# First expert stage, overflow loop: the place of TensorE's waits for the copies of the output banks

## What was changed

TensorE's waits for the two copies of an output move from the end of a loop turn to the point in front of the first output product of a turn, and its wait ahead of the loop for the last home item's copy is taken out. The two semaphores now start at 1 when the loop begins: VectorE raises one after that last home copy, ScalarE raises the other. So the counts that ScalarE waits for before the store are one higher.

```diff
--- before.py
+++ after.py
@@ -2936,6 +2936,9 @@
                     last.then_inc(over_used, 1)
 
                 def down_over(i, j):
+                    if j == 0:
+                        pe.wait_ge(over_y_by_v, i + 1)
+                        pe.wait_ge(over_y_by_a, i + 1)
                     unit = over_arrived(pe, i, 4 + j).rearrange("p (k n) -> p k n", k=2)
                     for b in range(2):
                         for ab in range(2):
@@ -2964,7 +2967,6 @@
                     pe.wait_ge(h_copied, at + 1)
                     for j in range(2):
                         down(at, j)
-                pe.wait_ge(y_copied, EXPERTS)
                 last = last_over(pe)
                 with pe.Fori(0, last + 1) as i:
                     pe.wait_ge(over_copied, i * 2 + 2)
@@ -2978,8 +2980,6 @@
                     pe.wait_ge(over_h_copied, i + 1)
                     for j in range(2):
                         down_over(i, j)
-                    pe.wait_ge(over_y_by_v, i + 1)
-                    pe.wait_ge(over_y_by_a, i + 1)
                 pe.wait_ge(over_row_loaded, last * 16 + 48)
                 pe.wait_ge(over_copied, last * 2 + 4)
                 for t in range(NT):
@@ -3032,6 +3032,7 @@
                     act.wait_ge(y_copied, at + 1)
                     for ab in range(2):
                         act.dma_start(rows[at * CAP:(at + 1) * CAP, ab * HALF:(ab + 1) * HALF], y[at % 2][lane(ab), 0:HALF]).then_inc(y_stored, 16)
+                act.nop().then_inc(over_y_by_a, 1)
                 last = last_over(act)
                 with act.Fori(0, last + 1) as i:
                     act.wait_ge(over_used, i * SLOTS + 3)
@@ -3040,8 +3041,8 @@
                     act.wait_ge(over_used, i * SLOTS + 6)
                     act.wait_ge(y_stored, i * 16 + 32 * EXPERTS)
                     act.copy(y[0][:, HALF:D], y_bank[1][:, :]).then_inc(over_y_by_a, 1)
-                    act.wait_ge(over_y_by_v, i + 1)
-                    act.wait_ge(over_y_by_a, i + 1)
+                    act.wait_ge(over_y_by_v, i + 2)
+                    act.wait_ge(over_y_by_a, i + 2)
                     act.dma_start(rows[bass.ds(i * P + OVER_AT, P), :], y[0]).then_inc(y_stored, 16)
                 act.wait_ge(y_stored, last * 16 + (32 * EXPERTS + 16))
                 act.nop().then_inc(all_stored, 1)
@@ -3096,6 +3097,8 @@
                         overflow_table()
                     if at == 4:
                         weight_pairs()
+                dve.wait_ge(y_copied, EXPERTS)
+                dve.nop().then_inc(over_y_by_v, 1)
                 last = last_over(dve)
                 with dve.Fori(0, last + 1) as i:
                     dve.wait_ge(over_silu, i + 1)
```

## The computation

```python
def moe(h, router_w, router_b, w_gate, w_up, w_down):
    t = h.reshape(-1, D_MODEL)
    scores = jax.nn.sigmoid((t @ router_w).astype(jnp.float32))
    ...
    combine = jnp.sum(jax.nn.one_hot(expert_idx, N_EXPERTS, dtype=jnp.float32) * wts[..., None], axis=1)

    def expert(acc, p):
        wg, wu, wd, gate_col = p
        y = (jax.nn.silu(t @ wg) * (t @ wu)) @ wd
        return acc + gate_col[:, None] * y, None

    out, _ = lax.scan(expert, jnp.zeros(t.shape, jnp.float32), (w_gate, w_up, w_down, combine.T))
    return out.reshape(shp).astype(h.dtype)
```

## The kernel as it stood

| what | value |
|---|---|
| time, median of 3 runs | 2649.55 us (2649.49 to 2649.79) |
| the profiled execution's own time | 2643.84 us |
| its span | 2642.0 us |
| granted TensorE clock, mean | 0.934 |
| PE busy | 2322.6 us (88%) |
| DVE busy | 975.9 us (37%) |
| ACT busy | 502.7 us (19%) |

### One profiled run, no edit

How to read it: one execution, slowest core, us unless ns; L and a number is a source line. 1 busy time by engine, 2 the same in 40 slices (tenths; PEclk the granted TensorE clock), 3 DMA queues, 4 the chain that set the end, 5 groups by cost and what they waited for, 6 DMA issues and landing times. The chain is left out here.

```text
span 2642.0 us, 32727 instructions
## 1 busy us (share of the span) xinstructions
PE 2322.6 (88%) x13421; PEld 1622.7 (61%) x13421; DVE 975.9 (37%) x1999; ACT 502.7 (19%) x970; POOL 70.2 (3%) x78
## 2 busy tenths in 40 slices
PE   7999978897999679999786988877968999879997
PEld 6887867786888534454774455533437567755554
DVE  1465134312000259995476221100021356233333
ACT  0132411101000020012321021000012566121111
POOL 0000022102000000000000001000010000000000
PEclk8999989998999889999797978999978999979998
DMA  7443462146542412564100327999952122379995
GB/s 248 143 136 103 141 225 99 49 144 248 199 151 79 158 37 82 185 207 149 48 1 32 143 112 299 393 400 410 334 208 80 64 81 80 158 288 393 402 393 222
DMA packets 239092, 483.70 MB, mean 183 GB/s; under 512 B 13235, under 2 KB 192485, under 8 KB 209637
## 3 DMA queue, kind: packets, MB, share of 16 engines
q1 hardware_dynamic: 218304, 439.33, 45.7%
q0 software_dynamic: 6480, 23.60, 2.3%
q10 hardware_dynamic: 14164, 18.76, 2.1%
HBM read 454.91 MB, written 26.74 MB: 182 GB/s over the span
## 5 line engine op out<-in xcount | busy, mean ns | idle before, releaser
L1817 PE MATMUL bank<-hn,weights 128*128 128x512 f32 x640 | 279.0, 596 | 7.4 <-PEq L189 7.4
L1817 PEld LDWEIGHTS bank<-hn,weights 128*128 128x128 f32 x640 | 121.4, 191 | 157.8 <-issue 157.7
L1890 DVE SCALAR_TENSOR_TENSOR conv_sum<-mixer_then_weights_ahead,vec,conv_sum 128x572 f32<-128x572 f32 x240 | 174.8, 808 | 0.0
L511 PE MATMUL bank<-u,weights 128*128 128x256 f32 x768 | 171.0, 380 | 0.9 <-PEq L189 0.9
L3388 PE MATMUL bank<-hn,weights 128*128 128x512 f32 (+1 forms) x512 | 169.2, 488 | 0.0
L511 PEld LDWEIGHTS bank<-u,weights 128*128 128x128 f32 x768 | 145.2, 190 | 24.7 <-issue 6.0
L1462 PE MATMUL bank<-u,weights 128*128 128x256 f32 x704 | 154.2, 383 | 3.7 <-PEq L189 3.7
L1462 PEld LDWEIGHTS bank<-u,weights 128*128 128x128 f32 x704 | 135.1, 192 | 22.6 <-issue 3.9
L3388 PEld LDWEIGHTS bank<-hn,weights 128*128 128x128 f32 x512 | 96.0, 190 | 65.3 <-issue 58.4
L3540 DVE SCALAR_TENSOR_TENSOR x_both<-bank,mod_later,x_both 128x256 f32<-128x256 f32 x144 | 63.1, 479 | 159.6 <-PE bank L2627 157.3
L2264 PE MATMUL bank<-mixer_then_weights_ahead,weights 128*128 128x512 f32 x256 | 111.7, 597 | 0.0
(11 more groups left out here) (560 smaller groups left out, 3377.1 us busy)
## 6 DMA issues: line engine op xcount, KB each, us to landing
weights<-in_mod_w SPq DMA_DIRECT2D x48, 1024.0 KB, 7.3
weights<-in_w_in SPq DMA_DIRECT2D x36, 1024.0 KB, 5.1
weights<-in_moe_w_gate SPq DMA_DIRECT2D x36, 1024.0 KB, 18.7
weights<-in_moe_w_up SPq DMA_DIRECT2D x36, 1024.0 KB, 19.7
weights<-in_moe_w_down SPq DMA_DIRECT2D x36, 1024.0 KB, 19.4
weights<-in_ab_w_in SPq DMA_DIRECT2D x20, 1024.0 KB, 5.2
mixer_then_weights_ahead<-in_moe_w_gate SPq DMA_DIRECT2D x20, 1024.0 KB, 30.1
mixer_then_weights_ahead<-in_moe_w_up SPq DMA_DIRECT2D x20, 1024.0 KB, 30.5
```

The source lines that it names most:

```text
L511: last = pe.matmul(bank(n), unit[:, k, m * P:(m + 1) * P], x(k), start=k == 0, stop=k == ktiles - 1)
L1817: last = pe.matmul(tile_bank(n)[:, :], unit[:, k, lane * P:(lane + 1) * P], hn[:, k, :], start=k == 0, stop=k == DC - 1)
L1890: ins = dve.scalar_tensor_tensor(s, x, w, s, ALU.mult, ALU.add)
```

## Measured

New time over old: 0.9972, so close to no change.

| kernel | median us | lowest to highest | runs |
|---|---|---|---|
| before | 2649.55 | 2643.53 to 2650.34 | 7 |
| changed | 2640.68 | 2639.32 to 2644.67 | 7 |

The ratio of the runs is 0.9972 with a 95% interval of 0.9961 to 0.9984, which on 2649.55 us is 7.4 us less (4.2 to 10.3). The medians are 8.9 us apart. Both are more than the forecast's 4.2 us, though the interval reaches down to it, and the median lies under the forecast range of 2642.9 to 2648.6.

A forecast was written before the change was run, and what follows sets the result against it. TensorE's matmuls were taken to bound the loop. Inner boundaries (2.5 to 4.4 us) and the entry (copy 0.7, load up to 1.2) were summed to 3.2 to 5.6, taken as 4.2: 2645.3 us, range 2642.9 to 2648.6.

The forecast's parts named there:

- The place of the gain: First expert stage's overflow loop: gaps of 4.4 us at three inner boundaries and 1.9 us before the first turn would shrink.
- all of it would reach the end: After the loop: last copies, store and gather follow the last product, so the whole 3.2 to 5.6 us shortens the kernel.
- the moved waits would be met: Before a turn's output products: the banks are needed again only after 16 us of gate, up and turning products.
- what stays at a boundary: Inner loop boundaries: the turn of the loop may stay, so each gives 0.8 to 1.5 us, three give 2.5 to 4.4.
- the turn of the loop: Inner boundary: 0.7 us from the copy's end to the next product, part semaphore and part branch, which may stay.
- the idle time of the row: First inner boundary: 1.51 us from the last output product's end to the next gate product's start.
- The entry: Before the first loop turn, a 1.9 us gap: the copy's 0.7 us surely goes, the count's load up to 1.2 us.
- the sum: Inner boundaries and entry together: 3.2 to 5.6 us less, of which 4.2 us was taken.
- weight loads are a whole turn ahead: In the loop: weight loads, first at 1853.44 for use at 1874.53, are early enough for an earlier product.
- The way to slower that was named: Tail and next stage: two more 20 us stretches at clock 0.81, gain lost, add 7.6 us, 2657.2 us; slower chance 0.05.

## Afterwards

### Why the forecast was too small

The forecast was 2645.3 us, 4.2 us less than before, with a sum of 3.2 to 5.6 us. It gave a chance of 0.22 to a gain of more than 0.2%. The kernel took 2640.68 us; the ratio gives 7.4 us less (0.28%), with an interval from 4.2 to 10.3.

**The place of the gain was right.** The forecast said that the stops at the loop's boundaries and at its entry would shrink and that all of it would reach the end. The main cause of the gain is that TensorE no longer stops at the loop's entry and at its three inner boundaries. In the two traces this is 6.88 us: 1.74 us at the entry, 1.67, 1.68 and 1.69 us at the boundaries and 0.10 us in the last turn. With the inner boundaries alone changed, the kernel took 5.8 us less (ratio 0.9978, interval 0.9967 to 0.9989). With the entry alone changed it took 2.6 us less (ratio 0.9990, interval 0.9978 to 1.0002). That the moved waits would be met long before the banks are written held too: the first turn's copy ends at 1874.54 and the next output product starts at 1889.76, and no idle time in the changed loop is put down to these copies. The gain left the stage whole: from the last copy to the first gather it is 3.84 us before and 3.83 us after.

**The step that failed: what stays at a boundary.** The forecast kept up to 0.7 us of each inner boundary back for the turn of the loop, because the first product came 0.7 us after the copy's end. Nothing stayed. In the changed kernel the weight loads pass the boundary at their plain spacing of 0.43 us (1872.69, 1873.12, 1873.55). TensorE's sequencer takes the branch while earlier products are still in the queue: its first branch starts at 1866.7, 6.9 us ahead of the product behind the boundary (1873.55). In the kernel before it starts at 1874.0, behind the copy's end at 1873.84. So the branch was on the path only because the wait had held it back until the queue was empty. The run with a wait for TensorE's own last product shows that part by itself: the period was 24.05 to 24.10 us against 23.18 without a wait and 24.87 with the waits for the copies. So 0.9 us of a boundary's 1.7 us are the emptying of the queue, the semaphore, the branch and the new start together, and 0.8 us are the copies. The Trainium skill tells the same, in "TensorE: Matmul & The Clock Gate", section "Step-by-step: what each phase is for": the sequencer goes on to the next instruction without waiting for the array to drain, and one product's drain overlaps the next one's fill. This trace agrees, with the even 0.43 us and the branch at 1866.7. For the branch alone, the Trainium skill has about 51 ns, or 108 ns with a compare, in "Advanced Engine Details and Errata", section "Control Flow Timing". The traces of the two kernels differ, and the measurement decides: the three branches back have rows of 207 to 242 ns, and only the last, which leaves the loop, has 76 ns.

**The second part of the same step: the idle time of the row was taken as a ceiling.** The forecast took 1.51 us, the idle time of the first boundary's row, as the most that could go. The period fell by 1.67 to 1.69 us. The row's idle time begins at the end of the last product, 0.59 us after its start; a queued product would have started 0.43 us after it. This is 0.16 us more, and with it the 1.51 us are the 1.67 measured. At the other two boundaries the idle time was 1.43 us; 0.16 us and the 0.09 us by which a group of 32 products is shorter without a stop ahead of it (13.90 instead of 13.99 us) make it the measured 1.68 and 1.69. The last turn gave 0.10 us in the same way, a term that the forecast did not have. The Trainium skill says in "Perfetto Trace Analysis", section "Tensor Engine Instruction (MATMUL, LD_WEIGHTS)", that the end of a product in the profile is estimated, and here the rows' starts give the better measure.

**The entry was in its range but on the upper side, and the sum left a part of it out.** The forecast had 0.7 us for sure for the copy and up to 1.2 us more for the load of the loop's count, so up to 1.9 us. The trace gave 1.74 us. But the sum's upper end, 5.6 us, is 4.4 and 1.2 us alone; with the copy's 0.7 us it would have been 6.3 us. (At the lower end, three times 0.8 us is 2.4, not 2.5 us.) Even 6.3 us is less than the 6.88 us of the trace. With only the order of the load and the wait exchanged, the idle time fell from 1.92 to 1.09 us, so the load with its register steps was 0.83 us of it; the other 0.91 us of the gain are the wait for the copy and the new start. What the forecast did not see is that the entry sits right behind a stretch in which weight transfers end TensorE's idle times. It said that weight loads are a whole turn ahead; that holds from the second turn on, but the first turn's second unit came late in two other executions. TensorE stood for it for 1.14 us with the entry alone changed and for 0.66 us with the wait for its own product. The entry's gain therefore differs from one execution to the next.

**The whole kernel.** With the 6.9 us of the trace the forecast would have been 2642.7 us, which lies inside the interval that the ratio gives (2639.2 to 2645.3). The distance from there to the median of 2640.68 us is 2.0 us and is not explained by the trace. One kernel's runs are that far apart by themselves: 19 further runs of the kernel before went from 2641.75 to 2654.54 us. One source of this is visible. The transfers-bound stretch of the last expert stage, with transfers busy for 0.96 of the time, took 271.1 us in the profiled execution of before and 274.6 us in that of the changed kernel, with the same products; over all six kernels profiled it took 271.1 to 274.7 us, and 274.0 us in the one that is the kernel before with only the load and the wait exchanged. The code ahead of the loop is a second source: the last home item's output products start between 1843.25 and 1846.43 us in the six, though none of them changes anything there. Another is the clock: in the run with the inner boundaries alone, a few products behind the entry ran at the lower level and cost 1.7 us, behind a stop of the same 1.92 us that cost no clock in the kernel before. No part of the measured gain was shown to come from the clock or the later stages. The forecast range ended at 2642.9 us, so the mis-sized terms by themselves put the time 0.2 us below it; the other 2.0 us of the miss are the unexplained part.

The way to slower that was named, that the later stages would show more stretches at a low clock, did not come: from the last copy to 403 us later the granted clock was 0.89 before and 0.90 after, and this part took 0.85 us less.

### What to carry to other kernels

A wait that TensorE makes right behind its own last product can cost more than the work it waits for: here 0.9 us a turn without any copy in the wait, and 0.8 us for the copies. Put it in front of the first instruction that truly needs it, and count the gain by the starts of the products on both sides against their plain spacing, not by the idle time of the row. Where the place that is made earlier follows a stretch bound by transfers, ask of the next few transfers whether they will have landed.

### What the runs showed of the hardware

The loop's turn on TensorE, with its branch and its waits on counts that are worked out in the loop, cost no time that can be seen as long as products were queued: 0.43 us between weight loads across the boundary, the same as within a group of products. The branch back has a row of 207 to 242 ns on TensorE's sequencer and was taken 6.9 us ahead of the product behind it when nothing held it. The load of a loop's count from SBUF into TensorE's register, a row of 0.49 us, stood for 0.83 us with its register steps when it came behind a wait, and fell out of the idle time when it came ahead of it.
